# Group sizes [1, 2, 3, 2] in place of [1, 2, 2, 3] in an encoder block with product-key experts

### What does this kernel compute?

```python
def peer_ffn(xn, wq, subkeys, u_tab, v_tab):
    q = (xn @ wq).reshape(bsz, s, PEER_HEADS, 2, PEER_DQ // 2)            # 8 heads
    sc = jnp.einsum('bshcd,hcnd->bshcn', q, subkeys)
    s1, i1 = lax.top_k(sc[..., 0, :], PEER_TOPK)                          # 16 of 128
    s2, i2 = lax.top_k(sc[..., 1, :], PEER_TOPK)
    cand = (s1[..., :, None] + s2[..., None, :]).reshape(bsz, s, PEER_HEADS, 256)
    top_s, ci = lax.top_k(cand, PEER_TOPK)
    e_idx = i1[ci // 16] * 128 + i2[ci % 16]                              # of 16384 experts
    gates = jax.nn.softmax(top_s, axis=-1)
    u = jnp.take(u_tab, e_idx, axis=0)                                    # rows of 1024 float32
    a = jnp.einsum('cd,chkd->chk', xn, u)
    w = gates * jax.nn.gelu(a, approximate=False)
    return jnp.einsum('chk,chkd->cd', w, jnp.take(v_tab, e_idx, axis=0))
```

### What was edited?

The last two group sizes are exchanged. DENSE, the size of the last group, falls from 3 tiles to 2, and SLOTTED rises from 5 to 6, so that 768 slots are placed instead of 640. A block's score matmuls get 256 columns instead of 384, its row matmuls number 4 instead of 6 in the source, and the build has 64 batches instead of 96. GT, the largest size, stays 3, and so do all buffers. In the schedule's formulas the TensorE duration of front steps is multiplied by 1.2 instead of 1.24, and an assertion on how many slots stand ahead of a norm asks for 4 more.

```diff
-SIZES = [1, 2, 2, 3]
+SIZES = [1, 2, 3, 2]
 GROUPS = len(SIZES)
@@ front_steps
     out += [("expert", 0.0, 4.3, 0.0)] * (4 * n)
-    return [(k, 1.24 * p, d, mb) for k, p, d, mb in out]
+    return [(k, 1.2 * p, d, mb) for k, p, d, mb in out]
@@ schedule
             spent += slots_at(hi, *c)
-            assert k != "norm" or i == len(stages) - 2 or done >= SL * (min(sum(SIZES[:i + 2]), SLOTTED) - XB) + LAG
+            assert k != "norm" or i == len(stages) - 2 or done >= SL * (min(sum(SIZES[:i + 2]), SLOTTED) - XB) + LAG + 4
```

### Where does the old version spend its time?

The page is one execution under the profiler, slowest core; times in us unless marked ns, Lnnn a source line. Parts: engine busy times, 40 slices in busy tenths (PEclk is TensorE's granted clock), DMA queues, the critical chain, the costliest instruction groups (busy, mean ns, idle before and its releaser), DMA issues.

```text
span 3521.1 us, 34409 instructions
## 1 busy us (share of the span) xinstructions
PE 2860.9 (81%) x11282; PEld 1885.5 (54%) x11282; DVE 2507.7 (71%) x5152; ACT 633.9 (18%) x1187; POOL 1436.9 (41%) x1284
## 2 busy tenths in 40 slices
PE   7877887857886749797660669989999999999995
PEld 6776666745675627555440554545454555454552
DVE  3317776798775999777799996756575666666666
ACT  2411531104411025410100550000000000000000
POOL 0000445314462136466311005645465655555553
PEclk9998999878997979898885999999999999999997
DMA  4253769738698468699741449999999999999996
GB/s 176 91 196 135 277 238 409 291 105 293 219 399 321 154 211 307 208 360 405 272 137 60 180 181 389 409 376 359 369 399 376 374 401 366 370 400 396 369 375 223
DMA packets 290189, 1018.66 MB, mean 289 GB/s; under 512 B 28963, under 2 KB 69179, under 8 KB 271836
## 3 DMA queue, kind: packets, MB, share of 16 engines
q0 software_dynamic: 184320, 671.17, 50.8%
q1 hardware_dynamic: 105692, 345.30, 26.1%
HBM read 978.60 MB, written 37.75 MB: 289 GB/s over the span
## 4 chain that ended last, share of the span: by engine, by line
PE 37%; DVE 13%; DMA 7%; issue 3%; SPq 1%; ACT 1%; POOL 1%; DVEq 0%; POOLq 0%; ACTq 0%
PE ps L912 17%; PE ps L920 17%; DMA wbuf<-in_peer_v_dram 3%; DVE arena L1469 2%; DMA vbuf<-in_peer_v_dram,idx 2%; DVE hcur L1501 2%; DVE arena L1466 1%; DVE ubuf L1486 1%; SPq L595 1%; PE ps L903 1%; DMA kv<-in_peer_v_dram 1%; DMA ubuf<-in_peer_u_dram,idx 1%; PE ps L795 1%; PE ps L873 1%; DVE st L1266 0%
## 5 line engine op out<-in xcount | busy, mean ns | idle before, releaser
L1567 POOL DMA_INDIRECT ubuf<-in_peer_u_dram,idx x640 | 764.8, 1195 | 1717.4 <-DVE a L1486 1206.4
L1501 DVE SCALAR_TENSOR_TENSOR hcur<-vbuf,w,hcur 128x1024 f32<-128x1024 f32 x640 | 823.7, 1287 | 56.1 <-DMA vbuf<-in_peer_v_dram,idx 52.9
L1486 DVE CUSTOM_DVE_ANT_0 ubuf<-ubuf,xn 128x1024 f32<-128x1024 f32 x640 | 780.2, 1220 | 47.2 <-DMA ubuf<-in_peer_u_dram,idx 42.8
L1567 POOL DMA_INDIRECT vbuf<-in_peer_v_dram,idx x640 | 671.9, 1050 | 339.5 <-issue 190.8
L912 PE MATMUL ps<-qxT,wbuf 128*128 128x384 f32 x1376 | 466.9, 494 | 23.5 <-DMA wbuf<-in_peer_v_dram 22.1
L912 PEld LDWEIGHTS ps<-qxT,wbuf 128*128 128x128 f32 x1376 | 265.4, 193 | 229.6 <-issue 46.8
L920 PE MATMUL ps<-wbuf,arena 128*128 128x512 f32 x780 | 345.3, 592 | 2.4 <-DVE arena L1479 2.4
L873 PE MATMUL ps<-qxT,wbuf 128*128 128x256 f32 (+2 forms) x1024 | 250.8, 402 | 19.0 <-DMA gwide<-in_skt_dram 18.3
L832 PE MATMUL ps<-gwide,wbuf 128*128 128x256 f32 (+2 forms) x1024 | 243.6, 393 | 2.7 <-ACT oT L1048 2.7
L920 PEld LDWEIGHTS ps<-wbuf,arena 128*128 128x128 f32 x780 | 148.1, 190 | 175.9 <-issue 156.4
L912 PE MATMUL ps<-qxT,kv 128*128 128x384 f32 x672 | 225.4, 489 | 11.0 <-DMA kv<-in_peer_v_dram 11.0
(11 more groups left out here) (187 smaller groups left out, 3277.5 us busy)
## 6 DMA issues: line engine op xcount, KB each, us to landing
wbuf<-in_wpk_dram SPq DMA_DIRECT2D x114, 1024.0 KB, 8.0
wbuf<-in_ut_dram SPq DMA_DIRECT2D x86, 512.0 KB, 6.8
wbuf<-in_peer_v_dram SPq DMA_DIRECT2D x86, 512.0 KB, 9.4
kv<-in_ut_dram SPq DMA_DIRECT2D x42, 512.0 KB, 6.9
kv<-in_peer_v_dram SPq DMA_DIRECT2D x42, 512.0 KB, 9.3
g_scratch<-kv SPq DMA_DIRECT2D x16, 1024.0 KB, 3.8
gwide<-g_scratch SPq DMA_DIRECT2D x4, 3072.0 KB, 42.6
arena<-g_scratch SPq DMA_DIRECT2D x4, 3072.0 KB, 38.6
```

What stands on the lines that cost most here:

```text
L1486: dve.tensor_tensor_reduce(ubuf[n % NU][:], ubuf[n % NU][:], xn[:, b, :], 1.0, 0.0, ALU.mult, ALU.add, a16[:, n // TOPK % 2, k:k + 1]).the ...
L1501: dve.scalar_tensor_tensor(out=h, in0=vbuf[n % NV][:], scalar=w16[:, n // TOPK % 2, n % TOPK:n % TOPK + 1], in1=h, op0=ALU.mult, op1=ALU.a ...
L1567: pool.indirect_dma_start(rows[n % ring][:], None, table[:, :], bass.IndirectOffsetOnAxis(indices[:, n:n + 1], 0)).then_inc(landed[n % rin ...
```

### What were the times without the change?

| | |
|---|---|
| median of 3 runs | 3522.88 us (3521.8 to 3525.89) |
| profiled execution | 3522.88 us, span 3521.1 us |
| busy share of the span | PE 81%, DVE 71%, POOL 41%, ACT 18% |
| data moved by DMA | 1018.66 MB, 671.17 MB of it gathered rows |
| mean rate | 289 GB/s |
| granted TensorE clock, mean | 0.914 |
| fronts of groups 1 to 3 | about 325 to 1929 us |
| build, 96 batches | 1929 to 2115 us |
| blocks and end | 2115 to 3521 us |
| slots issued | 640: about 287 in the fronts, 9 in the build, 344 in the blocks |

### What was expected?

The prediction took the blocks as bound by PE and DMA, then by DMA alone, and the fronts' gating by DMA, retrieval by DVE. 3523 + 350 (fronts) - 226 (blocks) - 60 (build) = 3587, stated as 3580 us, range 3450 to 3680.

### What happened to the run time?

Run time went up by 1.6%.

| | before | after |
|---|---|---|
| median | 3524.39 us (3521.8 to 3533.42, 4 runs) | 3581.86 us (3577.9 to 3588.74, 4 runs) |
| ratio | 1 | 1.0161, 95% interval 1.0142 to 1.0179 |
| span of the profiled execution | 3521.1 us | 3579.0 us |
| busy PE, DVE, POOL | 81%, 71%, 41% | 70%, 77%, 49% |
| moved by DMA | 1018.66 MB at 289 GB/s | 1137.13 MB at 318 GB/s |

The changed kernel is slower by 1.6%. The trace puts the borders of the phases at the first VectorE instruction of each kind. The table sums each phase over the fronts of groups 1 to 3 (seven tiles in both kernels) and counts the slots by their adds on VectorE, which trail the gathers by 20.

The account below looks back on a forecast made before the run.

Parts of the forecast that it names:

- The blocks stay bound by DMA and take 460 MB at 390 GB/s, 226 us less: Blocks: 295 slots, 134 MB of streamed tables and 17 MB of gates take 1180 us against 1406, or -226.
- bound twice: Blocks before the change: PE busy 1249 of 1285 us, and DMA share 0.99 with 382 GB/s, both taken as limits.
- the floor that the prediction had put at 7.1: Blocks: with two tiles instead of three, a block's PE time falls from 10.7 to about 7.1 us.
- The build loses a third, 60 us less: Build ahead of the blocks: it loses a third of its 186 us, -60.
- 168 more slots in the fronts cost 350 us: Fronts: some 115 slots at 2.6 us in full stretches (+300), the rest in attention at about 1 us (+50).
- VectorE's idle time would hide them: Fronts: 301 idle DVE us hide most slots, growth only about 150 us, ending near 3390 us; chance of faster 0.28.
- Gating is full on the DMA, retrieval on VectorE (2.6 us a slot in both), attention has some slack (1 us a slot): Fronts: gating at DMA share 1.01, retrieval at 74.7 of 75 us on DVE; some 115 slots there, the rest in attention.
- Slower, since slots move from stretches where DMA hides under PE into fronts that are already full: Whole kernel: slots leave blocks where PE covers DMA for full fronts, so 3580 us; chance of slower 0.66.
- the sum of 3587 us: Whole kernel: 3523 + 350 for fronts - 226 for blocks - 60 for build, stated as 3580 us.

### Why was the prediction right?

The forecast was 3580 us, slower than before; measured were 3582 us against 3524. The main cause: the change takes from the dense part a third of its TensorE work, and pays with 128 more slots, each 1.05 MB of gathered rows and 2.5 us of VectorE. With three dense tiles TensorE held the blocks, and slots beside it were almost free; with two, the blocks are held by the DMA, and no slot is free any more. The runs show both prices:

- With 128 of the 640 slots left out (all but 9 of them from the blocks) and everything else of the kernel before in place, the time fell by only 64 us, from 3530 to 3466, 0.5 us a slot, and TensorE was busy 1233.93 of 1235 us in the blocks.
- With two dense tiles and 640 slots, as many of them in the fronts as before (one tile's experts left out), the kernel took 3357 us against 3530: the smaller dense part saves 173 us, and spreading the slots anew saves 65 more (3293 us).
- Putting the left-out tile's 128 slots back on top of that costs 289 us, 2.26 us a slot. 289 is more than 173 + 65 = 238, and that is the loss: 51 us by these runs, 57 us between the two kernels themselves, as the kernel before took 3530 us beside these runs and 3524 us beside the changed one.

Step by step:

- *The blocks stay bound by DMA and take 460 MB at 390 GB/s, 226 us less.* Right for the kernel after, -246 us measured: the stage moved 453 MB at 397 GB/s, and 406 GB/s at a share of 1.03 without its end. Not right for the kernel before, whose blocks were taken to be bound twice, by TensorE and by DMA: with 119 slots fewer in them they lost only 31 us, so it was TensorE that held them, and the DMA share of 0.99 misled. They didn't stay bound by DMA, they became so. In the changed kernel with half of the gathered bytes the blocks fell to 915 us, where TensorE was busy all the time (750.00 of 750 us): 128 blocks of 7.15 us, the floor that the prediction had put at 7.1.
- *The build loses a third, 60 us less.* Mis-sized: -26 us. It lost 32 of its 96 batches, but got 20 slots instead of 10. With two dense tiles the build took 163, 180 and 187 us with 14, 20 and 25 slots in it, some 2.3 us a slot, which makes an estimate of 155 us for 10 slots, 50 us less than before the change.
- *168 more slots in the fronts cost 350 us.* 171 more cost 333 us. With the two dense tiles of the changed kernel but only the 292 slots of before the fronts took 1573 us against 1575, so it is the slots that make them longer. The thought that VectorE's idle time would hide them fails: VectorE got 405 us more work in the fronts and only some 70 us of that went into time in which it had been idle. A part may be indirect: the granted clock fell from 0.86 to 0.81 in the fronts, and TensorE's busy time on the same work rose from 1132 to 1183 us. No run separates what that adds to the 333 us.
- *Gating is full on the DMA, retrieval on VectorE (2.6 us a slot in both), attention has some slack (1 us a slot).* Right on what holds them, a little high on the price: gating, output projection and retrieval took 246 us for 106 slots, 2.3 us each. Halving the columns of a slot's two VectorE operations took 94 us off retrieval, 70 off attention and 10 off gating with output projection; halving the gathered bytes took 70 us off gating with output projection and nothing off the other two. Attention paid 54 us for 48 slots, 1.1 us each.
- *Slower, since slots move from stretches where DMA hides under PE into fronts that are already full.* The sign and the cheap slots of before (0.5 us each) hold, the reason misses. Once there are two dense tiles, moving is not what costs: 91 slots moved from the last stages into the fronts save 65 us, for a slot costs 1.91 us there and 2.60 us in the last stages. What costs is that 128 are added after the cover is gone.
- Fronts, blocks and build missed the forecast by -17, -20 and +34 us, which nearly cancel, and the sum of 3587 us was rounded down to 3580 without a reason. So the agreement within 2 us is luck; the single terms, 17 to 34 us off, show how near the working was.
- The sum has no term for the schedule's lower factor of 1.2 on TensorE's front steps. With it back at 1.24 the ratio to before was 1.0209 instead of 1.0161, with intervals that just don't touch, though only 6 slots changed stage. It is worth about 17 us to the changed kernel. The phases suggest that it works by where single slots stand, out of gating, attention and queries and into retrieval; that is not shown apart.

A slot's dot took 1223 ns for 128x1024 float32 by the profile. The Trainium skill, "VectorE: DVE Perf Modes", section "The TRN2 errata", gives (N + 151) / 0.96 ns for a float32 tensor_tensor add, which makes an estimate of 1224 ns for N = 1024 and of 691 ns for N = 512. The dot, a fused multiply and sum, agrees: 1223 ns, and 688 ns where it ran on 512 columns. The scaled add took 1285 and 750 ns.

### What carries over to other kernels?

Where a stage is held by one engine and nearly full on a second, work taken off the first gains only down to the second's time: here a third less TensorE work would have given (10.7 - 7.15) x 128 = 454 us in the blocks, and with 640 slots still placed they got 144 us shorter (1383 to 1239). Price the work that comes in exchange at its price after the change, not at the one it had in the shadow of the old limit (here 2.26 against 0.5 us). To size it, multiply counts out per phase, and ask in each which of the resources its window shows at the full. A high DMA share alone is no proof: the blocks before showed 0.99 while TensorE held them, and so did those of the changed kernel with half of the gathered bytes, at 0.95. What tells is who waits: in the blocks TensorE waited for VectorE's multiply with the gates, which stands behind the slots, for 97 us after the change and not at all before it.

### What did the runs show of the hardware?

- The 16 DMA engines moved 403 to 406 GB/s with a share of 1.02 to 1.03 in the blocks of five kernels, gathers of 4 KB rows and streamed blocks mixed. The kernel before reached 382 GB/s in its blocks at a share of 0.99, while TensorE was what held them. The Trainium skill, "DMA: Bandwidth & Descriptors", section "Where 436 GB/s comes from", says that for transfers between HBM and SBUF the HBM side (~358 GB/s) binds; the same page has 425 GB/s for 16 MB, measured with one core while the other of its pair was idle. On this one core the measurement decides: 406 GB/s, between the two.
- The granted clock was lower where TensorE's busy share was lower: 0.86 in the fronts before (1132 of 1575 us busy), 0.81 after (1183 of 1909); in the blocks 0.93 when TensorE was busy 871 of 1010 us, and 1.00 (2.4 GHz) when it was busy 750 of 750. A value below 1 is a mean over stretches at 2.4 and at 1.2 GHz. The DMA-bound blocks moved 404 to 406 GB/s at clocks from 0.92 to 0.96, so there the lower clock cost nothing that the traces show.
